# Sixteen experts' token rows: gathered as quarter rows and turned by VectorE block transposes in place of TensorE transposes

## The edit

- The scratch tensor holds each row in another column order: quarter q of a row has, for every k, the 32 columns from 128k + 32q. The norm before it writes these quarters in four operations instead of one, and the router's weights are put into the same order once at the start by GpSimd.
- The gathers fetch quarter rows: four indirect DMAs for the sample (xg_s) and two for the prompt (xg_p), in place of one of whole rows and one of half rows. Four index lists are made from each list, by one more add and four (two) more small TensorE transposes.
- VectorE turns the gathered rows in SBUF with 32x32 block transposes, one instruction of 128x1024 and one of 128x512, at chunk step 5 of each expert, in place of the 12 TensorE transposes.
- ScalarE's high copies and VectorE's low subtractions read that SBUF tile instead of PSUM: sample and prompt are an operation each, where there were four of 128x384.
- In the first half of down TensorE now does sample and prompt for depths 0 to 5 before it waits for the last hidden columns.
- Ahead of the first expert, one weight chunk's low part goes from VectorE to GpSimd, and TensorE does its idle matmuls (six for three) before its wait and no longer transposes the first rows.

```diff
-        h2_halves = h2_dram.rearrange("r (h d) -> (r h) d", h=2)
+        h2_quarters = h2_dram.rearrange("r (q d) -> (r q) d", q=4)
...
# GpSimd, ahead of the first expert
-                    pool.indirect_dma_start(out=xe_s[:, :], out_offset=None, in_=h2_dram,
-                                            in_offset=bass.IndirectOffsetOnAxis(ap=gi_s[:, 0:1], axis=0)
-                                            ).then_inc(xs_in, 16)
+                    for g in range(4):
+                        pool.indirect_dma_start(out=xg_s[:, g, :], out_offset=None, in_=h2_quarters,
+                                                in_offset=bass.IndirectOffsetOnAxis(ap=gi_s[:, g:g + 1], axis=0)
+                                                ).then_inc(xs_in, 16)
+                    pool.wait_ge(w_hi_done, MOE_CHUNK + 2)
+                    pool.wait_ge(w_lo_done, MOE_CHUNK + 1)
+                    i = (MOE_CHUNK + 1) % 2
+                    pool.tensor_tensor(wlo[:, i, :, :], wraw[:, i, :].rearrange("p (k n) -> p k n", k=KT),
+                                       whi[:, i, :, :].bitcast(F32), ALU.subtract).then_inc(w_lo_done, 1)
...
# GpSimd, gather(e1)
-                pool.indirect_dma_start(out=xe_h[:, :], out_offset=None, in_=h2_halves,
-                                        in_offset=bass.IndirectOffsetOnAxis(ap=gi_h[:, 0:1], axis=0)
-                                        ).then_inc(xp_in, 16)
+                for g in range(2):
+                    pool.indirect_dma_start(out=xg_p[:, g, :], out_offset=None, in_=h2_quarters,
+                                            in_offset=bass.IndirectOffsetOnAxis(ap=gi_p[:, g:g + 1], axis=0)
+                                            ).then_inc(xp_in, 16)
...
             def expert(e):
-                pool.wait_ge(xturn, (e + 1) * 4)
+                pool.wait_ge(x_turned, e * 2 + 2)
                 gather(e + 1)
...
# ScalarE
-            def turned_out(n, pairs):
-
-                for kk in pairs:
-                    act.wait_ge(xturn, n * 4 + kk + 1)
-                    act.activation(depth_pair(kk, slice(0, TOK)), turned(kk), ACT.Copy).then_inc(xhi_done, 1)
+            def sample_hi(e1):
+
+                act.wait_ge(x_turned, e1 * 2 + 1)
+                act.activation(xT[:, :, 0:P], xts[:, :, :], ACT.Copy).then_inc(xhi_done, 1)
+
+            def prompt_hi(e1):
+
+                act.wait_ge(x_turned, e1 * 2 + 2)
+                act.activation(xT[:, :, P:TOK], xtp[:, :, :], ACT.Copy).then_inc(xhi_done, 1)
...
                     if j == 7 and not last:
-                        turned_out(e + 1, (0, 1))
+                        act.wait_ge(tile_done, e * TILES + 2 + 16)
+                        sample_hi(e + 1)
...
-                    if j == 9 and not last:
-                        turned_out(e + 1, (2, 3))
+                    if j == 8 and not last:
+                        prompt_hi(e + 1)
...
# VectorE
+            def turned_sample(n):
+
+                dve.wait_ge(xs_in, n * 64 + 64)
+                dve.transpose(out=xts.rearrange("p k (g j) -> p g k j", j=32),
+                              in_=xg_s.rearrange("p g (k c) -> p g k c", c=32)).then_inc(x_turned, 1)
+
+            def turned_prompt(n):
+
+                dve.wait_ge(xp_in, n * 32 + 32)
+                dve.transpose(out=xtp.rearrange("p k (g j) -> p g k j", j=32),
+                              in_=xg_p.rearrange("p g (k c) -> p g k c", c=32)).then_inc(x_turned, 1)
...
-                        stt(out=h2[:, t % 4, :], in0=x2[:, j, :], scalar=small[:, 3, j:j + 1], in1=gain2[:, :],
-                            op0=ALU.mult, op1=ALU.mult).then_inc(h2_done, 1)
+                        for q in range(4):
+
+                            def of_quarter(ap):
+                                return ap.rearrange("p (k q c) -> p k q c", q=4, c=32)[:, :, q, :]
+
+                            ins = stt(out=h2[:, t % 4, 256 * q:256 * q + 256].rearrange("p (k c) -> p k c", c=32),
+                                      in0=of_quarter(x2[:, j, :]), scalar=small[:, 3, j:j + 1],
+                                      in1=of_quarter(gain2[:, :]), op0=ALU.mult, op1=ALU.mult)
+                        ins.then_inc(h2_done, 1)
...
+                    if j == 5 and not last:
+
+                        dve.wait_ge(xhi_done, e * 2 + 2)
+                        dve.wait_ge(xlo_done, e * 2 + 2)
+                        turned_sample(e + 1)
+                        turned_prompt(e + 1)
...
-                    if j == 7 and not last:
-                        turned_out(e + 1, (0, 1))
+                    if j == 8 and not last:
+                        dve.wait_ge(xhi_done, e * 2 + 3)
+                        tt(xT[:, :, TOK:TOK + P], xts[:, :, :], xT[:, :, 0:P].bitcast(F32), ALU.subtract
+                           ).then_inc(xlo_done, 1)
+                    if j == 9 and not last:
+                        dve.wait_ge(xhi_done, e * 2 + 4)
+                        tt(xT[:, :, TOK + P:2 * TOK], xtp[:, :, :], xT[:, :, P:TOK].bitcast(F32), ALU.subtract
+                           ).then_inc(xlo_done, 1)
...
# TensorE
-            pe.wait_ge(xs_in, 16)
-            for k in range(KT):
-                last = pe.transpose(first_bank(k % 4)[:, 2 * (k // 4) * P:2 * (k // 4) * P + P],
-                                    xe_s[:, k * P:(k + 1) * P], ident)
-            last.then_inc(first_turn, 1)
-            keep_busy(pb[2], 3)
-            pe.wait_ge(rt_v, 5)
+            keep_busy(pb[2], 6)
+            pe.wait_ge(quarters_done, 2)
+            for g in range(2):
+                pe.transpose(pb[5][:, 32 + 16 * g:48 + 16 * g], quarters[:, g * P:(g + 1) * P], ident[0:NE, 0:NE])
...
-                if not last_one:
-                    turn(e + 1, (0, 1))
                 pe.wait_ge(hlo_done, e * 8 + 6)
                 pe.wait_ge(red_done, e * 16 + 20)
...
                     else:
-                        down_sample()
-                        down_prompt()
-                    if half == 0 and not last_one:
-                        turn(e + 1, (2, 3))
+                        down_sample(range(6))
+                        down_prompt(range(6))
+                        pe.wait_ge(hlo_done, e * 8 + 8)
+                        down_sample(range(6, KT)).then_inc(tile_done, 1)
+                        down_prompt(range(6, KT)).then_inc(tile_done, 1)
```

More of the change, by code:

```diff
@@ L163, in hybrid_encoder @@
         half_m = at("half_m", 123, [NE, P])
+        quarters = at("quarters", 126, [NE, 512])
         xe_s = at("xe_s", 48, [P, D])
         xe_p = at("xe_p", 52, [64, D])
-        xe_h = at("xe_h", 52, [P, D // 2])
+        xg_s, xg_p = at("xg_s", 48, [P, 4, 256]), at("xg_p", 52, [P, 2, 256])
+        xts, xtp = at("xts", S0 + 16, [P, KT, P]), at("xtp", 54, [P, KT, 64])
         xT = at("xT", 56, [P, KT, 2 * TOK], F32R)
@@ L215, in hybrid_encoder @@
         idx_p = at("idx_p", o + 2.7, [64, NE], U32)
-        idx_h = at("idx_h", o + 5.15, [P, NE], U32)
-        idx_f = at("idx_f", o + 5.25, [64, NE])
+        quad = at("quad", o + 5.2, [NE, 4])
+        idx_f = at("idx_f", o + 5.25, [P, NE])
         ti_p = at("ti_p", o + 5.35, [64, 1], U32)
+        ix_s, ix_p = at("ix_s", o + 3.6, [P, NE, 4], U32), at("ix_p", o + 3.85, [P, NE, 2], U32)
+        gi_s, gi_p = at("gi_s", o + 4.0, [P, 4], U32), at("gi_p", o + 4.05, [P, 2], U32)
+        ti_s = at("ti_s", o + 4.1, [P, 1], U32)
         gcur_s = at("gcur_s", o + 2.8, [P, 1])
         gcur_p = at("gcur_p", o + 2.85, [64, 1])
-        gi_s = at("gi_s", o + 2.9, [P, 1], U32)
-        gi_h = at("gi_h", o + 2.95, [P, 1], U32)
         si_s = at("si_s", o + 3.0, [P, 1], U32)
         si_p = at("si_p", o + 3.05, [64, 1], U32)
+        router2 = at("router2", S0 + 2, [P, KT, NE])
         pmark2 = at("pmark2", o + 3.3, [1, 8])
@@ L647, in _ @@
             pool.dma_start(gain[:, :], gains[0]).then_inc(gain_in, 16)
+            pool.wait_ge(fixed_in, 32)
+            for q in range(4):
+                for b_ in range(4):
+                    own.step(pool.tensor_copy(
+                        router2[32 * b_:32 * b_ + 32, 2 * q:2 * q + 2, :],
+                        p_("router")[32 * q:32 * q + 32, :].rearrange("p (h k n) -> p h k n", h=2, k=4)[:, :, b_, :]))
+            own.wait()
+            pool.tensor_copy(p_("router"), router2[:, :, :].rearrange("p k n -> p (k n)")).then_inc(router_done, 1)
             for s, (t0, nt, blocks, cap) in enumerate(SEQS):
@@ L848, in gather @@
                 pool.tensor_tensor(pmark[:, 0:1], pmark[:, 1:2], pmark[:, 2:3], ALU.add).then_inc(adds_done, 1)
-                if not first:
-                    pool.indirect_dma_start(out=xe_s[:, :], out_offset=None, in_=h2_dram,
-                                            in_offset=bass.IndirectOffsetOnAxis(ap=gi_s[:, 0:1], axis=0)
+                for g in range(0 if first else 4):
+                    pool.indirect_dma_start(out=xg_s[:, g, :], out_offset=None, in_=h2_quarters,
```

(126 more changed lines are left out.)

34 lines of the change are left out of this document (5 added, 29 removed).

## The program it belongs to

```python
def expert_choice_ffn(x, w_router, w_gate, w_up, w_down):
    t = b * s
    cap = CAPACITY_FACTOR * t // N_EXPERTS        # 128 rows of the sample, 64 of the prompt
    xf = x.reshape(t, d)
    aff = jax.nn.softmax(jnp.einsum('td,de->te', xf, w_router), axis=-1)
    gate, idx = lax.top_k(aff.T, cap)
    xe = xf[idx]
    hid = jax.nn.silu(jnp.einsum('ecd,edf->ecf', xe, w_gate)) * jnp.einsum('ecd,edf->ecf', xe, w_up)
    ye = jnp.einsum('ecf,efd->ecd', hid, w_down) * gate[..., None]
    return jnp.zeros_like(xf).at[idx.reshape(-1)].add(ye.reshape(-1, d))
```

## The kernel as it stood

| what | value |
| --- | --- |
| time, median of 3 | 1924.56 us (1924.18 to 1929.99) |
| profiled execution: its span | 1929.0 us |
| TensorE matmul busy | 1840.9 us (95%) |
| VectorE busy | 1460.2 us (76%) |
| ScalarE busy | 1052.6 us (55%) |
| GpSimd busy | 316.4 us (16%) |
| 1110 to 1167 us, one expert: TensorE / VectorE / ScalarE busy | 56.93 / 44.81 / 33.43 us |
| the same stretch: DMA share, GB/s | 0.75, 254 |

### Its profile

The page is one execution under the profiler, slowest core; times in us unless marked ns, Lnnn a source line. Parts: engine busy times, 40 slices in busy tenths (PEclk is TensorE's granted clock), DMA queues, the critical chain, the costliest instruction groups (busy, mean ns, idle before and its releaser), DMA issues. The chain is left out here.

```text
span 1929.0 us, 31574 instructions
## 1 busy us (share of the span) xinstructions
PE 1840.9 (95%) x11506; PEld 1643.3 (85%) x11506; DVE 1460.2 (76%) x2278; ACT 1052.6 (55%) x1526; POOL 316.4 (16%) x335
## 2 busy tenths in 40 slices
PE   6999999998999999988979999999999999999995
PEld 6888878887689978767959999999999999999994
DVE  4444788999776578898767777777878777787886
ACT  4334337886851532487335556555555655555564
POOL 1000002223940100136010121110011111001110
PEclk9999999999999999999979999999999999999998
DMA  6323230000141523201356777777777777777886
GB/s 212 104 99 126 94 114 1 1 1 23 34 164 56 219 77 97 89 1 67 131 217 212 262 265 261 248 227 249 249 262 265 261 246 231 248 248 265 310 272 235
DMA packets 62756, 325.14 MB, mean 169 GB/s; under 512 B 8336, under 2 KB 14608, under 8 KB 32464
## 3 DMA queue, kind: packets, MB, share of 16 engines
q1 hardware_dynamic: 46640, 265.55, 38.8%
q0 software_dynamic: 16032, 58.47, 10.4%
HBM read 287.55 MB, written 34.87 MB: 167 GB/s over the span
## 5 line engine op out<-in xcount | busy, mean ns | idle before, releaser
L2621 PE MATMUL psum<-xT,whi 128*128 128x384 f32 x1024 | 294.8, 360 | 1.4 <-DVE xT L2119 1.4
L2621 PE MATMUL psum<-xT,whi_x 128*128 128x384 f32 x1024 | 293.7, 359 | 0.0
L2048 DVE TENSOR_TENSOR wlo_x<-wraw_x,whi_x 128x2048 fp32r<-128x2048 f32 x96 | 218.4, 2287 | 59.0 <-ACT whi_x L1326 58.9
L2622 PE MATMUL psum<-xT,wlo 128*128 128x192 f32 x1024 | 257.0, 251 | 0.0
L2622 PE MATMUL psum<-xT,wlo_x 128*128 128x192 f32 x1024 | 256.5, 250 | 0.0
L2142 PE MATMUL psum<-ht_hi,whi 128*128 128x512 f32 (+1 forms) x624 | 238.1, 382 | 11.0 <-DVE ht_lo L1410 6.9
L2143 PE MATMUL psum<-ht_lo,whi 128*128 128x512 f32 (+1 forms) x624 | 235.7, 378 | 0.0
L2144 PE MATMUL psum<-ht_hi,wlo 128*128 128x512 f32 (+1 forms) x624 | 235.6, 378 | 0.0
L2048 DVE TENSOR_TENSOR wlo<-wraw,whi 128x2048 fp32r<-128x2048 f32 x94 | 213.4, 2283 | 17.8 <-ACT whi L1326 17.8
L2622 PEld LDWEIGHTS psum<-xT,wlo 128*128 128x128 f32 x1024 | 196.5, 192 | 0.6
L2622 PEld LDWEIGHTS psum<-xT,wlo_x 128*128 128x128 f32 x1024 | 195.7, 191 | 0.0
(11 more groups left out here) (402 smaller groups left out, 4180.3 us busy)
## 6 DMA issues: line engine op xcount, KB each, us to landing
wraw<-moe_chunks SPq DMA_DIRECT2D x96, 1024.0 KB, 6.1
wraw_x<-moe_chunks SPq DMA_DIRECT2D x96, 1024.0 KB, 6.8
wraw<-w_in_chunks SPq DMA_DIRECT2D x36, 1024.0 KB, 5.0
wraw<-w_out_chunks SPq DMA_DIRECT2D x8, 1024.0 KB, 5.6
xin<-x POOLq DMA_DIRECT2D x12, 512.0 KB, 5.8
acc_scratch<-x POOLq DMA_DIRECT2D x12, 512.0 KB, 3.4
h_scratch<-h POOLq DMA_DIRECT2D x12, 512.0 KB, 4.3
fin<-acc_scratch SPq DMA_DIRECT2D x11, 512.0 KB, 10.9
```

The costliest lines, as they stand in the source:

```text
L2048: tt(moe_lo[i % 4], moe_raw[i % 4].rearrange("p (k n) -> p k n", k=KT), moe_hi[i % 4].bitcast(F32), ALU.subtract).then_inc(w_lo_done, 1)
L2621: mm(bank[:, 0:2 * TOK], hi[:, k, cols], xT[:, k, :], start=(k == 0), stop=False)
L2622: last = mm(bank[:, 0:TOK], lo[:, k, cols], xT[:, k, 0:TOK], start=False, stop=(k == KT - 1))
```

## Expected

TensorE was taken to set the pace in the experts. Removed transposes give 9 us at most, less 6 us (3 for chunk 11's low part, 3 for norm and first gathers): about 3 us gained, 1922 us, range 1911 to 1945.

## On the chip

Slower: a run takes 3.1% more time than it did.

The changed kernel takes 1986.76 us (median of 4 runs, 1979.0 to 1994.89) against 1927.28 us for the kernel before: a ratio of 1.0306, with a 95% interval of 1.028 to 1.0332. It is 3% slower. The execution that was profiled took 1979.0 us, the shortest of the four.

What follows compares the result with a forecast made beforehand.

Steps and rivals of the forecast that it cites:

- the term for the gathers' landing: Before VectorE's transposes: six issues may land at 1200 to 1202, costing TensorE 1 to 2 us per expert, about 1942 us.
- the low part of chunk 11: Behind the last tile it stands behind a 128x1024 subtraction, costing TensorE perhaps 0.2 us per expert, 3 us in all.
- what the transposes were worth: Removing TensorE's 12 transposes per expert gives 0.6 us per expert, times 15, 9 us at most.
- the first six: TensorE transposes, 1211.70 to 1212.59: removal gains nearly nothing, as the next matmul also waits for VectorE's last-tile reduction.
- the second six: TensorE transposes, 1221.81 to 1222.38: free to go, giving back 0.57 us per expert.
- VectorE's load: Block transposes of 128x1024 and 128x512 take an estimated 1.7 us on VectorE; short waits that follow absorb about that much.
- the norm in pieces and the first prompt gathers: Norm in four pieces and the first expert's two prompt gathers instead of one: add some 3 us.

Runs made afterwards that it cites:

- the late turn: The changed kernel with VectorE's block transposes moved from step 5 to the end of step 7, copies and subtractions to step 9: 1919.14 us, ratio 0.9948.

## Looking back

### Why the prediction was wrong

The forecast was 1922 us, range 1911 to 1945, with a chance of 0.34 for slower by over 0.3%. The changed kernel took 1986.76 us against 1927.28.

**The main cause.** VectorE now turns the rows at step 5 of each expert, some 12 us ahead of where TensorE had turned them (1199.4 against 1211.7 us in one expert of the kernel before), and they have not landed by then. GpSimd issues six gathers where it issued two. In one expert they start over 11.0 us, the last lands 7.0 us later, and VectorE stands 2.7 and 1.6 us; in the experts it stands 51.8 us in all. VectorE also reduces the tiles and makes the weights' low parts, so TensorE waits 52.8 us for it. With the transposes and their copies moved behind the last gate and up tile, and nothing else changed, the kernel took 1919.14 us. With the gathers of later experts left out (they all compute on the first expert's rows) it took 1924.96 us with the transposes where the change put them. With the gathers issued 4 to 6 us earlier it took 1928.54 us. Three different ways to have the rows there in time each bring back 58 to 68 us.

**The step that failed.** It is the term for the gathers' landing. The sum put it at nothing, and as a rival it was too small in two places. The prediction let the rows land at 1200 to 1202 us against a need at 1199.4; that is 14 to 16 us from the first issue. In the experts 2 to 12 they took 16.0 to 18.5 us, 16.8 in the median. The trace it went by had two issues 1.3 us apart; six in a row take 8.8 us from the first start to the last in the median expert, and up to 12.3 us. In the last three experts it went another way: the gathers were issued late, as the scatter ahead of them landed 3.5 to 5.7 us later than in the others, and VectorE stood 5.2 to 5.7 us for the sample's rows. And the stall was priced at 1 to 2 us per expert, where TensorE's waits alone are 3.5 us per expert (52.8 us over 15). The range did not even hold that price: 15 to 30 us on top of 1922 give 1937 to 1952 us, and it ended at 1945. The prediction's own numbers had the last landing only 2 us ahead of the need with two gathers; with six this case should have been the likeliest.

**A term that was missing: the clock.** Behind some of these waits TensorE fell to its lower level, 1.2 GHz instead of 2.4. After a wait of 3.45 us its 512-column matmuls started every 0.43 us instead of 0.23 us for the next 3.5 us, with a granted clock of 0.64 in that 4 us window; over the experts it was 0.98 against 1.00 before. Past the start of the first expert the timeline has nine such stretches of 3.0 to 5.7 us, each at most 1.5 us behind the start of the first matmul after a wait of 1.9 to 3.5 us, 32.4 us in all. At half the clock half of that is lost, 16 us, nearly a third of what the waits cost. Twelve other waits of 1.2 to 3.5 us had no such stretch behind them, one of them of 3.45 us as well; what decides is open. The Trainium skill (TensorE: Matmul & The Clock Gate, Part 1, on the gap between matmuls) gives 426.7 ns from start to start for 512 columns at 1.2 GHz; the 0.43 us here agrees.

**The sum closes.** From the first gate matmul to the last of the same line the kernel before took 873.2 us and the changed one 925.5 us, 52.3 us more. Waits of 55.0 us (the 52.8 and 2.2 for a low part in the last expert) against 0.8 before, plus 16 us of clock, less the 21.9 us that the transposes' places took before (0.57 and 0.89 us, 15 times), make some 48 us. Another 3 us are the delay by the low part of chunk 11 told below. This is the profiled execution. The median is 7.8 us longer; the granted clock of the other three was 0.968 to 0.973 where the profiled one had 0.978, so part of this may be the clock, but no trace shows it.

**Right: what the transposes were worth.** The prediction said that the first six stand inside a wait for the last tile's reduction and give nothing back, and that the second six give 0.57 us per expert. With the block transposes moved behind the last tile, six dummy TensorE transposes added at the first place took the kernel from 1919.14 to 1918.74 us, no cost; at the second place to 1926.22 us, 0.47 us per expert (0.67 by the traces). The wait itself guarded banks that only the second half of down writes. Moved there, it gave 14.4 us with the transposes gone (1919.14 to 1904.74 us) and only 3.5 us with them in place, in the kernel before (6.1 us by the traces). The TensorE transposes were worth about 18 us (1922.53 to 1904.74), but with the wait where it was only 8 us of that came back (1927.5 to 1919.14).

**Right in kind: VectorE's load.** The transposes take 1.25 and 0.71 us, 1.96 us together against 1.7 estimated. The prediction gave 3 us to the low part of chunk 11, which now stands behind a subtraction: with no gathers to wait for, the first matmul on chunks 10 and 11 starts 0.30 us behind the one before it and the next 0.34 us behind that, where both are 0.23 us with the transposes late. That is 0.18 us per expert, 2.7 us in all, as forecast. The whole distance between these two kernels is 5.8 us (4.6 by the traces); where the rest goes is open. The Trainium skill (Vector Engine (DVE) Microarchitecture Reference, on the transpose mode) has one element per cycle per lane. 1245 ns for 1024 float32 elements per partition are 1.2 ns for each, and a subtraction of that size took 1218 ns; no run here shows the cycle itself.

**Not settled: ahead of the first expert.** The prediction gave some 3 us to the norm in pieces and the first prompt gathers. The norm went from 1.28 to 1.67 us per tile, and the first gate matmul came at 1006.6 us instead of 1005.1; other runs with the same code up to there had it between 1004.5 and 1012.4 us, so these 1.5 us are not clear of the scatter. A cost of the gathers there was real and avoidable: GpSimd's prompt gathers stood behind a barrier that waited for VectorE's first transpose and the subtraction behind it. Issued ahead of it, 4.3 us came back (1904.74 to 1900.47 us, with the late turn and the moved wait).

### What to carry to other kernels

Work that moves to another engine also moves in time: check when its input lands, in the engine's own order, before counting what the old engine saves. An in-order engine that waits for a DMA holds all behind it, so put such a wait where that engine has slack and where the data has surely landed; here the same transposes some 14 us later turned 3% slower into 0.5% faster. When the margin is 2 us and the change stretches what fills it, the late landing belongs in the sum and not among the rivals. And when work is taken off the pacing engine, look for a wait that it was covering: the guard may be movable to where it is needed.

### What the runs showed of the hardware

- Gathers from GpSimd, with some 237 GB/s moved by the DMA engines in all, start about 1.8 us apart when six come in a row (8.8 us from first to last in the median expert, 7.9 to 12.3 in all), as each issue takes GpSimd between 0.94 and 3.5 us, though each moves only 128 KB. Each landed a median of 7.0 us (sample) or 6.9 us (prompt) after its issue. The same bytes in two gathers landed 9.9 and 9.7 us after their issue. Whether the number of issues or the 1 KB rows make the difference was not tried apart.
- A stall of 3.45 us cost TensorE another 1.6 us: eight matmuls at 0.43 us instead of 0.23 us. An equal stall one expert later cost nothing more, with a granted clock of 1.00 behind it. Of 21 waits of 1.2 to 3.5 us in the experts, nine had a stretch at the lower level behind them. The waits of at most 1.0 us in the kernel with the late turn left the granted clock at 1.00 over the experts.
- GpSimd's subtraction of 128x2048 float32 took 4.53 us, where VectorE takes 2.28 us.
